# Six moves in the order of a decoder layer's work, and one load on another queue

## The diff under test

The steps are put in another order in seven places: squares of the third tile one half earlier, their tree and sum earlier; the sums over the samples' old rows earlier, and the convolution's in two halves; squares of the fifth tile two output steps later; five output steps instead of four ahead of the last convolution; squares of the third attention block among the last output steps; one product with the values behind the last transposes; w_o pieces at a budget of 2.0 instead of 1.2. GpSimd asks for the keys' weights (ring pieces 8 to 11) after the second pooling group of the last tile instead of the fourth. SyncE loads the old rows ahead of the fifth tile. The second half of the first tile is loaded by ScalarE's queue behind the constants, not by SyncE's.

```diff
--- before.py
+++ after.py
@@ -151,6 +151,8 @@
                 yield "v", t, c
             yield "ev", t, c
             yield "tanh", t, c
+            if (t, c) == (0, 3):
+                yield "sq", "n1", 2, 0
             yield "glu", t, c
             if t == 0 and c % 2 == 1:
                 yield "shift", 0, c // 2
@@ -159,14 +161,13 @@
             if (t, c) == (0, 1):
                 yield "load", "x2"
     yield "cw", 3
-    yield "sq", "n1", 2, 0
     yield "sq", "n1", 2, 1
     for t in range(2):
         for c in range(4):
             yield "a", t, c
-            if (t, c) == (0, 3):
+            if (t, c) == (0, 0):
                 yield "tree", "n1", 2
-            if (t, c) == (1, 1):
+            if (t, c) == (1, 0):
                 yield "sum", "n1", 2
                 yield "rs", "n1", 2
     yield "load", "mem"
@@ -286,13 +287,16 @@
         if c == 2:
             yield "pme", 2
     yield "pool", 3
-    yield "sq", "n1", 4, 0
-    yield "sq", "n1", 4, 1
+    yield "samph",
+    yield "samp", 0
     for j in range(8):
         yield "wo", 2, j
-        if j == 2:
+        if j == 1:
+            yield "sq", "n1", 4, 0
+            yield "sq", "n1", 4, 1
+        if j == 3:
             yield "tree", "n1", 4
-        if j == 4:
+        if j == 5:
             yield "sum", "n1", 4
             yield "rs", "n1", 4
             yield "sq", "n2", 0, 0
@@ -307,7 +311,6 @@
 
 def last_steps():
 
-    yield "samph",
     yield "a", 4, 0
     yield "ae", 4, 0
     yield "a", 4, 1
@@ -333,17 +336,18 @@
             yield "pm", 3
             yield "silu", 3
             yield "pme", 3
+        if c == 1:
+            yield "samp", 1
     yield "sq", "n2", 1, 0
     yield "sq", "n2", 1, 1
-    yield "samp",
     yield "tree", "n2", 1
-    for j in range(4):
+    for j in range(5):
         yield "wo", 3, j
     yield from conv_steps(4)
     yield "sum", "n2", 1
-    for j in range(4, 8):
+    for j in range(5, 8):
         yield "wo", 3, j
-        if j == 5:
+        if j == 6:
             yield "lnsum", 4
             yield "ln", 4
             yield "rs", "n2", 1
@@ -363,6 +367,11 @@
         yield "h2", 1, j
         if j < 2:
             yield "h2", 0, 6 + j
+        if j == 2:
+            yield "sq", "n2", 2, 0
+            yield "sq", "n2", 2, 1
+        if j == 7:
+            yield "tree", "n2", 2
 
 
 def attn_steps():
@@ -376,9 +385,10 @@
             yield "pn", u - 1
         if u == 17:
             yield "pv", 2, 6
-            yield "pv", 2, 7
         if u >= 2:
             yield "tr", u - 2
+        if u == 17:
+            yield "pv", 2, 7
         if u < 16:
             yield "ex", u
         if 6 <= u < 17:
@@ -390,15 +400,11 @@
             yield "n2ssum",
             yield "rs", "n2s", 0
             yield "h2s",
-            yield "sq", "n2", 2, 0
-            yield "sq", "n2", 2, 1
         if u == 3:
-            yield "tree", "n2", 2
-        if u == 4:
             yield "sum", "n2", 2
             yield "rs", "n2", 2
             yield "sq", "n2", 3, 0
-        if u == 5:
+        if u == 4:
             yield "sq", "n2", 3, 1
         if u in (5, 6):
             for k in range(4):
@@ -440,7 +446,7 @@
     out += [(("s_sum",), 2.5), (("s_gap",), 3.0), (("s_soft",), 1.5), (("s_gap",), 3.0)]
     out += [(("s_v", i), 1.7) for i in range(32)]
     out += [(("s_o",), 2.0), (("s_gap",), 3.0), (("s_oT",), 1.0), (("s_gap",), 3.0)]
-    return out + [(("s_w", i), 1.2) for i in range(8)] + [(("s_xs",), 0.0)]
+    return out + [(("s_w", i), 2.0) for i in range(8)] + [(("s_xs",), 0.0)]
 
 
 def ffn_steps():
@@ -949,6 +955,7 @@
                 e.activation(out=dst, in_=dst, func=AF.Exp, scale=-0.5).then_inc(*ac.up(st))
 
             load(d_con, 0, con, con_d)
+            load(d_x[0][1], 0, X[0][:, 4:8, :], xtile(x_d, 0, 4, 8))
             use(EXP)
             e.wait_ge(*d_con.at(0))
             for st in steps():
@@ -1276,18 +1283,19 @@
                         *dv.up(("free",) + st, ("at", t, c)))
                 elif what == "samph":
                     e.wait_ge(*d_sp.at(0))
+                    e.wait_ge(*d_sc.at(0))
                     for i in range(4):
                         w = POOL_W[i]
                         e.tensor_reduce(out=hsum[:, i, :], in_=spv[:, i, :, 16 - w:15], axis=AX.X, op=ALU.add).then_inc(*dv.up(("hs", i)))
                 elif what == "samp":
-                    e.wait_ge(*d_sc.at(0))
-                    for c in range(4):
+                    cs = (2 * st[1], 2 * st[1] + 1)
+                    for c in cs:
                         e.tensor_tensor(out=scv[:, c], in0=scv[:, c], in1=ccol(C_CW + 31 * c, 30).unsqueeze(1).to_broadcast([128, NS, 30]),
                                         op=ALU.mult).then_inc(*dv.up(("scw", c)))
-                    for c in range(4):
+                    for c in cs:
                         e.wait_ge(*dv.at(("scw", c)))
                         e.tensor_reduce(out=hcon[:, c, :], in_=scv[:, c], axis=AX.X, op=ALU.add).then_inc(*dv.up(("hc", c)))
-                    for c in range(4):
+                    for c in cs:
                         e.wait_ge(*dv.at(("hc", c)))
                         e.tensor_scalar(out=hcon[:, c, :], in0=hcon[:, c, :], scalar1=ccol(C_CB + c), scalar2=None,
                                         op0=ALU.add).then_inc(*dv.up(*([("hcb", c)] + ([("samp",)] if c == 3 else []))))
@@ -1578,7 +1586,7 @@
                             e.tensor_tensor(out=dpl[:, i, 384:400], in0=tmp16, in1=an, op=ALU.subtract).then_inc(*gp.up(("pool", t, i)))
                         e.wait_ge(*gp.at(("pool", t, i)))
                         e.wait_ge(*gp.at(("pool_" if t in (0, 4) else "pool", t, i)))
-                        if t == 4 and i == 3:
+                        if t == 4 and i == 1:
                             e.wait_ge(*dv.at(("samp",)))
                             e.wait_ge(*mm.at(("kv", 1, 3)))
                             for r in range(8, 12):
@@ -1670,8 +1678,7 @@
             def load(sem, key, out, in_):
                 e.dma_start(out=out, in_=in_).then_inc(*sem.up(key))
 
-            for i in range(2):
-                load(d_x[0][i], 0, X[0][:, 4 * i:4 * i + 4, :], xtile(x_d, 0, 4 * i, 4 * i + 4))
+            load(d_x[0][0], 0, X[0][:, 0:4, :], xtile(x_d, 0, 0, 4))
             for i in range(2):
                 e.wait_ge(*d_x[0][i].at(0))
                 load(d_x[1][i], 0, X[1][:, 4 * i:4 * i + 4, :], xtile(x_d, 1, 4 * i, 4 * i + 4))
@@ -1693,12 +1700,11 @@
                     e.wait_ge(*dv.at(("kvo", w, i)))
                     e.dma_start(out=(ko_d, vo_d)[w][:, 2 * i:2 * i + 2, :], in_=memv[:, 2 * i:2 * i + 2, :]).then_inc(*s_kv[i].up(w))
                     if w == 1 and i == 3:
+                        load(d_sp, 0, spv.rearrange("p c b k -> p (c b k)"), sp_d)
+                        load(d_sc, 0, scv.rearrange("p c b k -> p (c b k)"), sc_d)
                         for q in range(4):
                             e.wait_ge(*s_kv[q].at(1))
-                        e.wait_ge(*mm.at(("kv", 1, 3)))
                         load(d_x[4][0], 0, X[4], xtile(x_d, 4))
-                        load(d_sp, 0, spv.rearrange("p c b k -> p (c b k)"), sp_d)
-                        load(d_sc, 0, scv.rearrange("p c b k -> p (c b k)"), sc_d)
                 elif st == ("load", "x3"):
                     for i in range(2):
                         e.wait_ge(*d_sh[i].at((2, 3)))
```

## The computation

```python
def layer(x, pool_hist, conv_hist, start_pos, mk, mv, ...):
    h = rmsnorm(x, g_mix)
    u = h @ w_in                                   # 1024 -> 1536: a (512), val (512), gate (512)
    a, val, gate = u[..., :512], u[..., 512:1024], u[..., 1024:]
    glu = val * jax.nn.sigmoid(gate)
    a_ext = jnp.concatenate([pool_hist, a], axis=1)
    g_ext = jnp.concatenate([conv_hist, glu], axis=1)
    ya = pool_mixer(a_ext, ...)                    # trailing means over 2/4/8/16, minus the token, 128x128 map
    yb = conv_mixer(g_ext, ...)                    # depthwise, width 31, then LayerNorm and silu
    x = x + jnp.concatenate([ya, yb], axis=-1) @ w_out
    x = x + cross_attn(rmsnorm(x, g_attn), mk, mv, w_q, w_o)    # 4 heads, 256 memory tokens
    h = rmsnorm(x, g_ffn)
    x = x + (jax.nn.silu(h @ w_gate) * (h @ w_up)) @ w_down     # 1024 -> 2816 -> 1024
    return x, a_ext[:, -15:], g_ext[:, -30:]

# mk, mv of the prompt: rmsnorm(mem) @ w_k, @ w_v. The layer is run for the prompt (8 x 2048 tokens, zero
# histories) and for 128 single sample tokens, which have old rows (15 for pooling, 30 for the convolution)
# and cached keys and values. Then a final rmsnorm of both.
```

## Baseline

| what | us |
|---|---|
| measured, three executions | 867.88, 873.78, 985.22 |
| the profiled execution | 864.23 |
| its span (slowest core; the others from 851.5) | 862.6 |
| TensorE busy (94%) | 810.8 |
| VectorE, ScalarE, GpSimd busy | 505.2, 319.1, 213.7 |
| chain of waits: share on TensorE, DMA, VectorE | 82%, 8%, 5% |
| first product of TensorE | at 14.80 |
| GpSimd's last issues of w_qt before the chain's transfer; end of that transfer | at 216.39; at 234.97 |
| DMA share and rate from 8.70 to 23.60 us | 0.87, 201 GB/s |

### Its profile

One profiled execution on the slowest core, in us unless ns is written; L12 is line 12 of the kernel. 1 busy time (PEld: TensorE's weight loads), 2 busy tenths in 40 slices (PEclk: granted clock), 3 DMA queues, 4 the chain that ended last, 5 costly groups with the idle time before them and its releaser, 6 DMA issues.

```text
span 862.6 us, 15703 instructions; the slowest of 8 cores (851.5 to 862.6 us)
## 1 busy us (share of the span) xinstructions
PE 810.8 (94%) x5180; PEld 449.7 (52%) x5197; DVE 505.2 (59%) x1008; ACT 319.1 (37%) x548; POOL 213.7 (25%) x304
## 2 busy tenths in 40 slices
PE   2989999998698999999999999999999999999995
PEld 1445656555454444445555555555555555555552
DVE  2586657587567996732124898577966841243212
ACT  2346464774628645311122231334114312223111
POOL 2148764658187000321000111001110110000000
PEclk9999999999899999999999999999999999999998
DMA  8948784604836802899984588533874643000101
GB/s 200 189 120 227 137 186 124 230 2 94 131 66 95 150 1 57 160 199 210 169 146 74 86 147 175 96 49 51 169 160 62 96 92 128 1 1 40 41 1 77
DMA packets 34799, 95.72 MB, mean 111 GB/s; under 512 B 4352, under 2 KB 10240, under 8 KB 32768
## 3 DMA queue, kind: packets, MB, share of 16 engines
q0 software_dynamic: 22608, 52.05, 39.5%
q1 hardware_dynamic: 11248, 39.03, 13.7%
q10 hardware_dynamic: 864, 3.64, 1.2%
HBM read 121.84 MB, written 17.23 MB: 161 GB/s over the span
## 4 chain that ended last, share of the span: by engine, by line
PE 82%; DMA 8%; DVE 5%; issue 2%; ACT 1%; SPq 1%; DVEq 0%; POOL 0%; ACTq 0%; POOLq 0%
PE ps L719 53%; PE ps L875 18%; PE ps L762 9%; DMA arena<-x 4%; DVE arena L1157 3%; DMA arena<-w_qt 2%; PE ps L773 1%; DMA arena<-arena 1%; DMA arena<-w_o 1%; SPq L1671 1%; PE ps L847 1%; DVE arena L1181 0%; ACT arena L987 0%; DVE arena L1183 0%; PE ps L818 0%
## 5 line engine op out<-in xcount | busy, mean ns | idle before, releaser
L719 PE MATMUL ps<-arena 128*128 128x416 bf16 (+3 forms) x2785 | 507.8, 341 | 10.3 <-DVE arena L1183 4.0
L719 PEld LDWEIGHTS ps<-arena 128*128 128x128 bf16 x2802 | 268.2, 98 | 238.9 <-issue 13.7
L875 PE MATMUL ps<-arena 128*128 128x416 bf16 (+1 forms) x880 | 156.5, 338 | 0.0
L1133 ACT ACTIVATE arena<-ps 128x416 f32<-128x416 f32 (+1 forms) x110 | 56.6, 514 | 235.3 <-PE ps L719 169.0
L1412 DVE TENSOR_TENSOR arena<-ps,arena 128x416 bf16<-128x416 f32 (+1 forms) x110 | 64.6, 587 | 132.9 <-PE ps L719 109.5
L875 PEld LDWEIGHTS ps<-arena 128*128 128x128 bf16 x880 | 85.7, 98 | 66.8
L1157 DVE SCALAR_TENSOR_TENSOR arena<-arena 128x416 bf16<-128x416 f32 (+9 forms) x160 | 97.2, 659 | 20.4 <-ACT arena L949 20.4
L762 PE MATMUL ps<-arena 128*128 128x416 bf16 (+1 forms) x480 | 90.9, 346 | 18.7 <-DVE arena L1190 17.4
L1472 DVE SCALAR_TENSOR_TENSOR arena<-arena 128x256 f32<-128x256 bf16 x252 | 104.5, 478 | 3.2 <-DMA arena<-ck 2.9
L762 PEld LDWEIGHTS ps<-arena 128*128 128x128 bf16 x480 | 47.4, 100 | 60.0 <-issue 26.3
L1552 POOL TENSOR_TENSOR arena<-arena 128x430 f32<-128x430 f32 (+7 forms) x50 | 50.6, 1012 | 55.8 <-DVE arena L1275 28.7
(11 more groups left out here) (118 smaller groups left out, 527.8 us busy)
## 6 DMA issues: line engine op xcount, KB each, us to landing
arena<-w_gu POOLq DMA_DIRECT2D x44, 256.0 KB, 15.5
arena<-arena SPq DMA_DIRECT2D x40, 223.0 KB, 5.7
arena<-ck POOLq DMA_DIRECT2D x32, 256.0 KB, 4.7
arena<-cv POOLq DMA_DIRECT2D x32, 256.0 KB, 4.5
y<-arena SPq DMA_DIRECT2D x8, 832.0 KB, 7.0
arena<-x SPq DMA_DIRECT2D x3, 1664.0 KB, 11.6
arena<-w_down POOLq DMA_DIRECT2D x2, 2048.0 KB, 52.7
arena<-x SPq DMA_DIRECT2D x4, 832.0 KB, 9.8
```

The source lines that it names most:

```text
L719: ins = e.matmul(out=out, lhsT=l, rhs=r, start=(n == 0), stop=(n == len(pairs) - 1))
L875: ins = e.matmul(out=b[:, 0:n], lhsT=dn[j][:, 128 * d:128 * d + 128], rhs=inter[:, j, 0:n], start=(j == 0), stop=(j == NJ - 1))
L1133: e.activation(out=sgv[:, 0:n], in_=psf(key)[:, 0:n], func=AF.Silu).then_inc(*ac.up(("free",) + key, ("sg", f, j)))
```

## A guess before measuring

The prediction took TensorE to bound the kernel and summed the waits touched: net 6 us for w_qt plus smaller terms, together 10.5 to 11 us (1.2%) from about 870, so 860 us, range 851 to 868.

## On the chip

Change in run time: +0.3%.

The changed kernel took 870.7 us (median of 12 runs) where the kernel before took 869.4 us beside it. The ratio is 1.003, with an interval of 1.0017 to 1.0042: slower by a little, where 860 us were forecast, with a range of 851 to 868. Run once more on another chip, the ratio was 1.0038 (1.0022 to 1.0055).

The account below looks back on a forecast made before the run.

Parts of the forecast that it names:

- What bounds the kernel: Whole kernel: TensorE, working 810.8 of 862.6 us; most of the rest a few waits, nearly all touched by the change.
- The weights, net 6 us gained: Memory keys' weights w_qt: 5 to 6 us of wait and about 2 of slow clock gone, less 1 to 2.
- 1 to 2 us for sharing the DMA engines with the copies: Before the last convolution: loss as the weights share DMA engines with shifted copies, partly covered by the fifth output step.
- the ten microseconds that the prediction reckoned with: GpSimd's request for w_qt: two pooling groups earlier and so roughly ten microseconds earlier.
- The adverse case: Last convolution: early weights starve the copies, old rows' sums delay products they need; 5 us wait, fallen clock, 874 us.
- a second cause, the sums in the gate loop: Last gate loop: the old rows' sums hold up the products that the last shifted copies need; part of the 874 us case.
- The slow clock, 2 us back: Stretch of w_qt's waits, granted clock 0.79: about 2 us gained; 17.27 us of work at 1.0 would save 3.6 at most.
- Squares and last values in attention, 2 us: Attention: squares taken off ScalarE, 1 of 2.1 us behind L1111; last values after transposes, 1 of 1.4 us behind L1121.
- w_o pieces, 1.5 us: w_o pieces spread wider: 1.5 of 2.1 us of waits gained.
- The third tile's squares, 0.5 us: Third tile: earlier squares gain 0.5 of the 4.0 us of waits behind L1183.
- The first tile's load, 0.5 us: First tile's second half: 0.5 of 17.4 us behind L1190, little because DMA is nearly saturated there.
- two terms of 0.5 us: The third tile's earlier squares and the first tile's second half, each counted as 0.5 us gained.

## Review

### Why the prediction was wrong

The main cause: the keys' weights w_qt, asked for 16 us earlier, run on the DMA engines at the same time as the last shifted copies, for which TensorE then waits 10.2 and 10.6 us on the slowest cores of two chips (7.7 and 8.9 of it in one piece) instead of 2.4. With that one request put back to its old place and all else of the change kept, the kernel took 858.9 us, a ratio to the kernel before of 0.992, where the whole change has 1.003 to 1.004. The early request and what it needs (the old rows loaded and summed earlier), put alone into the kernel before, made it 5.1 us slower (ratio 1.006).

Point by point:

- **What bounds the kernel.** TensorE, but for a few waits: right (810.8 of 862.6 us busy before, 818.8 of 868.4 changed). Nearly every wait that was named did change.
- **The weights, net 6 us gained: the step that failed.** Its one half held: w_qt's waits went (the stage of the folded keys fell from 24.3 to 17.8 us on cores 4 to 7, 5.1 us of it beside an output step of 1.4 us that moved away). The other half, 1 to 2 us for sharing the DMA engines with the copies, was in truth 9.4 us: the stage that ends with the last convolution rose by 10.8 us, output step included. The size was wrong because the time of the request was wrong. It came at 196.9 us, 16.2 us ahead of 213.1 and not ten; the two pooling groups left out take 16.7 us of GpSimd (195.7 to 212.4 us in the kernel before). So it fell between the copies' issues (193.4 to 200.4 us), and the DMA engines' share from 197 to 206 us went from 0.66 to 1.02. Copies of 223 KB took a median of 8.6 us from issue to landing instead of 4.3, and the last ones 15 us instead of 5 to 6. The extra output step, which covers the copies' wait where the request is late, could not cover that. The Trainium skill, in its page "DMA: Bandwidth & Descriptors", section "Queues, rings and completion order", says that each DMA engine goes round between the queues that have work for it, packet by packet; by that rule, short copies that meet a long load slow down though their own queue is free, and the trace agrees with its 8.6 beside 4.3 us.
- **Is it the sharing, and not the old rows' sums in the gate loop?** The sums stayed there when only the request was put back, and the copies landed in 4.2 us. When the request was held until the copies had landed, TensorE waited 1.1 us at most for copies and not at all for w_qt, and the kernel took 855.8 us, a ratio of 0.988. So the early weights were a good idea with a bad time. That request came 9.4 us ahead of its old time, about the ten microseconds that the prediction reckoned with, and 0.988 is about the gain that it forecast (860 of 870). Whether the copies lose their time in the engines' turns or in the memory that both write, no run separates.
- **The adverse case.** The prediction named this way of losing, at 874 us, but left it outside its range, which ended at 868. It added a second cause, the sums in the gate loop, that no run bears out: with the sums there and the request late, the stage of the last convolution took 106.0 us on cores 4 to 7, an output step more included, where the kernel before took 108.2.
- **The slow clock, 2 us back: missed on balance.** It was to rise as TensorE no longer waited for w_qt. On core 7 it did, from 0.79 to 0.85 between 216 and 240 us, but it fell there from 0.89 to 0.80 between 200 and 216, as the wait for the copies took that part over. On core 5 TensorE worked 0.26 of the 9 us from 206 to 215 us, the granted clock of that stretch was 0.81 and of the next seven 0.76, between the levels of 2.4 and 1.2 GHz; before, they were 0.82 and 1.00. With the wait gone, in the kernel that asks after the copies, it was 1.00 from 197 to 215 us and 0.91 in the next seven. Over the whole span the median of cores 4 to 7 went from 0.990 to 0.986.
- **A wait behind the wait.** Not all of w_qt's wait could be had. ScalarE works through its LayerNorm, a norm's root, two table loads and the silu before it empties the first folded keys, and 3.2 us of waits for it remain on every core (1.0 behind L953, 2.2 behind L1095). Before, they were in part hidden behind w_qt's waits: 0.4 us of them on core 2, 2.2 on core 5, 3.2 on core 0. ScalarE's timeline on core 5 of the changed kernel, first and last of those steps:

```profile
223.70 0.51 ACT L1023 ACTIVATE arena<-ps 128x400 f32<-128x400 f32 x1 [1.92 <-DVE arena L1353]
228.12 1.28 ACT L926 ACT_TABLE_LOAD   x1
229.41 2.56 ACT L1042 ACTIVATE arena<-arena 128x400 bf16<-128x400 f32 x4
231.87 4.46 ACT L1095 ACTIVATE arena<-ps 128x512 bf16<-128x512 f32 x9
```

- **Squares and last values in attention, 2 us: right, and too small.** From the first transposes to the first `dn` product (the product with w_down, which ends a tile's feed-forward stage) 4.3 us went; the waits of 1.9 and 1.4 us for ScalarE that stood there are gone, and the rest was not taken apart.
- **w_o pieces, 1.5 us: right in size.** From the third to the fourth tile's `dn` 96.9 became 95.4 us. But this stage changes from core to core: with w_qt asked for early and the w_o pieces left as they were, six cores took 95.6 us there and the other two 98.2 and 100.7. With the wider spread cores 4 to 7 have 95.4 us and none of the others more than 96.4.
- **The third tile's squares, 0.5 us: missed.** The tree of sums ended earlier, but the step that needs it was moved up by more. TensorE's sum on core 5, before and then changed:

```profile
53.10 0.51 PE L719 MATMUL ps<-arena 128*128 128x416 bf16 x2 [2.56 <-DVE arena L1183]
```

```profile
51.07 0.83 PE L725 MATMUL ps<-arena 128*128 128x416 bf16 x2 [2.93 <-DVE arena L1190]
```

  The wait is 2.93 instead of 2.56 us, and the granted clock from 51.0 to 54.5 us was 0.52 there and 1.00 before. But with w_qt's part of the change alone, which leaves this step in its place, the clock fell behind it too, on three of cores 4 to 7. Whether it is this move that makes the stretch up to the first convolution 1.5 us longer is open: that stretch varies by up to 4 us from core to core.
- **The first tile's load, 0.5 us: nothing.** The changed kernel has a ratio of 1.0038, with that load put back 1.0036. The argument held, the small gain allowed for did not come. The Trainium skill, in its page "DMA: Bandwidth & Descriptors", section "Rules for kernel authors", says that spreading DMAs over issuing engines gives no bandwidth, and these two ratios agree.
- **Not foreseen.** From the first to the second tile's `dn` the changed kernel takes 2.1 us more in this profile. On core 5 the samples' first pieces wait 1.9 us for w_q (0.6 before), and the granted clock from 440 to 450 us is 0.83 instead of 1.00. In the repeat on another chip cores 4 to 7 took 96.8 us there, as before, and cores 0 to 3 took 99.1. Why the clock falls behind this wait on some cores only is open.

All other moves together are worth what the kernel with the late request shows: a ratio of 0.992, some 6 us, where the prediction counted 4.5 to 5. Forecast and measured time lie 11 to 13 us apart, and the w_qt term is most of it: 6 us gained in the forecast, 5.1 lost when made alone. The other terms came out near their sum partly by luck: attention gave more than was counted, two terms of 0.5 us gave nothing, and with the late request the extra output step took 3.6 us of waits and slow clock from the convolution (108.2 to 106.0 us with 1.4 us more work in it), of which 2.1 us came back as waits at the folded keys.

### What to carry to other kernels

Before a load is moved up, put its new issue time and its length beside every other transfer of that stretch, and ask which of those TensorE waits for next. A quiet stretch of DMA between two transfers (a share of 0.10 here, from 206 to 215 us before the change) is the place to aim at, and a wait on the short transfers' landing keeps the long one out of their way: that took this kernel from a ratio of 1.003 to one of 0.988. Where a wait is put down to an engine that had long been done, compare the start of the product with the landings: here 1.0 to 2.6 us in front of the convolution's first half were such a wait for a copy. Work out the new issue time from the issuing engine's own timeline, not from a rough count of its steps. And when a wait is to go, look at what the other engines still have to do ahead of the same product: the next wait is already there (3.2 us here).

### What the runs showed of the hardware

Loads of 512 KB issued by GpSimd double the time of copies inside the on-chip memory that SyncE issues: 223 KB took a median of 8.6 us from issue to landing beside them and 4.2 to 4.3 us alone (15.1 us at most against 4.9 to 6.0), at 218 GB/s moved in all against 159. The long loads lose less: their median is 11.4 us beside the copies and 9.6 us when they are issued behind them.

The clock's fall after a wait costs again behind it: the convolution's second half took 4.34 us after a wait of 8.92 us, and 4.46 us after one of 2.80 us, while both halves together took 5.38 us where no wait stood before them. A short wait does not always bring it: on core 0 of the kernel before, that half took 2.79 us after a wait of 2.08 us.
